# Stick-breaking sums from a softplus split in a high and a low part

### Which function is being tuned?

```python
z = einsum('bqhd,bshd->bhqs', qb, k) * scale
mask = kpos[None, :] < tpos[:, None]
log_keep = where(mask, log_sigmoid(-z), 0.0)            
after = cumsum(log_keep, axis=3, reverse=True) - log_keep
a = where(mask, exp(log_sigmoid(z) + after), 0.0)
o = einsum('bhqs,bshd->bqhd', a, v)
```

### Which lines change?

The softplus of a head is split in an fp32r high part (ScalarE copy, into the place of `za`) and an fp32r low part (VectorE subtraction, in place of `sp`), in a new use of step 5, each in two pieces of 384 columns (tiles 2 and 3) and 896 columns (tiles 0 and 1). The sums are fp32r matmuls of both parts, and each later tile is accumulated by itself: 20 matmuls a head. The triangle and the minus ones are copied to fp32r once by GpSimd, whose additions of later tiles are gone.

```diff
+        def lower_r(at):
+            area = Area(at)
+            return [area.take_r(1, (NT - kt) * P)[:, 0, :] for kt in range(NT)]
...
+        za_at = A.at
         za, sp, aa = lower(A), lower(A), lower(A)
+        sp_hi, sp_lo = (lower_r(za_at + i * 10 * P) for i in range(2))
+        za_parts, sp_parts = ([a[:, 0:7 * P], a[:, 7 * P:10 * P]] for a in
+                              (arena_r[:, za_at:za_at + 10 * P], arena_r[:, za_at + 10 * P:za_at + 20 * P]))
+        sp_whole = [arena[:, za_at + 10 * P:za_at + 17 * P], arena[:, za_at + 17 * P:za_at + 20 * P]]
...
-        later1, later0 = A.take(P), A.take(2 * P)
+        sum_r = A.take_r(2, P)
...
             def sums(h, kt):
                 bank = banks["z", h, kt]
-                pe.wait_ge(*dve_made["sp", h, kt])
-                last = kt == NT - 1
-                mm(pe, from_kt(bank, kt), lhsT=cst("tri"), rhs=sp[kt], start=False, stop=last, skip_group_check=True,
-                   done=("r", h, kt) if last else None)
-                if not last:
-                    both = kt == NT - 2
-                    mm(pe, bank[:, (kt + 1) * P:(kt + 2) * P], lhsT=cst("nones"), rhs=sp[kt + 1][:, 0:P], start=False,
-                       stop=both, skip_group_check=True, done=("r", h, kt) if both else None)
-                    if not both:
-                        pe.wait_ge(*pool_made["later", h, kt])
-                        mm(pe, from_kt(bank, kt + 2), lhsT=cst("nones"), rhs=later1 if kt else later0, start=False,
-                           stop=True, skip_group_check=True, done=("r", h, kt))
+                if (h, kt) == (0, NT - 1):
+                    pe.wait_ge(*pool_made["sum_r"])
+                pe.wait_ge(*dve_made["sp lo", h, kt < 2])
+                for part, sp_part in enumerate((sp_hi, sp_lo)):
+                    last = part == 1 and kt == NT - 1
+                    mm(pe, from_kt(bank, kt), lhsT=sum_r[:, 0, :], rhs=sp_part[kt], start=False, stop=last,
+                       skip_group_check=True, done=("r", h, kt) if last else None)
+                    for later in range(kt + 1, NT):
+                        last = part == 1 and later == NT - 1
+                        mm(pe, from_kt(bank, later), lhsT=sum_r[:, 1, :], rhs=sp_part[later], start=False, stop=last,
+                           skip_group_check=True, done=("r", h, kt) if last else None)
...
                 if h:
-                    act.wait_ge(*dve_made["sp", h - 1, kt])
+                    act.wait_ge(*filled["r", h - 1, 0])
...
+                if h < SB and r == 5:
+                    for first in (2, 0):
+                        act.wait_ge(*dve_made["sp", h, first])
+                        act.activation(za_parts[first // 2], sp_whole[first // 2], ACT.Copy)\
+                           .then_inc(*act_made.mark(("sp hi", h, first)))
...
+                if h < SB and r == 5:
+                    for first in (2, 0):
+                        dve.wait_ge(*act_made["sp hi", h, first])
+                        dve.tensor_tensor(sp_parts[first // 2], sp_whole[first // 2], za_parts[first // 2], ALU.subtract)\
+                           .then_inc(*dve_made.mark(("sp lo", h, first == 0)))
...
         def pool_sb(pool):
-            for step in range(SB * STEPS + 4):
...
+            pool.tensor_copy(sum_r[:, 0, :], cst("tri")).then_inc(*pool_made.mark("tri_r"))
+            pool.tensor_copy(sum_r[:, 1, :], cst("nones")).then_inc(*pool_made.mark("sum_r"))
+            yield
```

### What did one profiled run look like?

The page is one execution under the profiler, slowest core; times in us unless marked ns, Lnnn a source line. Parts: engine busy times, 40 slices in busy tenths (PEclk is TensorE's granted clock), DMA queues, the critical chain, the costliest instruction groups (busy, mean ns, idle before and its releaser), DMA issues.

```text
span 2538.9 us, 31794 instructions
## 1 busy us (share of the span) xinstructions
PE 2432.1 (96%) x11990; PEld 1939.0 (76%) x11996; DVE 1405.5 (55%) x2366; ACT 1022.6 (40%) x1732; POOL 272.6 (11%) x260
## 2 busy tenths in 40 slices
PE   8998899999999999999999989999999899999998
PEld 7876787888877888878887756768788667677886
DVE  3555555655646666566365448847433459565333
ACT  3664653322334444433133335344322344444223
POOL 0000111000000000100000235202001133011001
PEclk9998899999999999999999999999999999999999
DMA  5211003433332111233334212101222211102321
GB/s 198 92 50 34 1 26 106 147 137 108 128 128 94 51 59 51 67 132 136 114 125 157 83 50 71 62 26 43 88 94 92 75 59 66 42 26 67 101 98 50
DMA packets 58038, 211.75 MB, mean 83 GB/s; under 512 B 6432, under 2 KB 6560, under 8 KB 57888
## 3 DMA queue, kind: packets, MB, share of 16 engines
q1 hardware_dynamic: 57456, 208.86, 23.9%
q10 hardware_dynamic: 432, 0.85, 0.1%
HBM read 207.60 MB, written 2.10 MB: 83 GB/s over the span
## 4 chain that ended last, share of the span: by engine, by line
PE 81%; DVE 8%; ACT 5%; issue 4%; DMA 1%; POOL 1%; SPq 0%; ACTq 0%; DVEq 0%; POOLq 0%
PE bank L446 73%; PE last_bank L446 5%; PE bank L456 3%; DVE arena L1088 2%; ACT wparts L531 1%; DMA ring<-weights_dram 1%; DVE wparts L535 1%; DVE arena L2170 1%; DVE arena L2172 1%; POOL rstd L590 0%; DVE hv L2651 0%; DVE small L781 0%; DVE hT L693 0%; ACT arena L1079 0%; DVE hv L685 0%
## 5 line engine op out<-in xcount | busy, mean ns | idle before, releaser
L446 PE MATMUL bank<-hT,wparts 128*128 128x512 f32 x5568 | 1353.7, 399 | 25.3 <-DVE wparts L535 12.1
L446 PEld LDWEIGHTS bank<-hT,wparts 128*128 128x128 f32 x5568 | 1040.6, 190 | 271.6 <-issue 25.3
L535 DVE TENSOR_TENSOR wparts<-ring,wparts 128x1024 fp32r<-128x1024 f32 x290 | 366.8, 1265 | 459.1 <-ACT wparts L531 458.9
L446 PE MATMUL bank<-arena_r,wparts 128*128 128x512 f32 x2400 | 569.0, 397 | 0.0
L446 PEld LDWEIGHTS bank<-arena_r,wparts 128*128 128x128 f32 x2400 | 452.5, 189 | 109.0
L531 ACT ACTIVATE wparts<-ring 128x1024 fp32r<-128x1024 f32 x332 | 348.4, 1049 | 194.5 <-PE bank L446 150.9
L769 ACT ACTIVATE arena<-bank,small 128x128 f32<-128x128 f32 (+3 forms) x192 | 101.1, 527 | 151.1 <-DVE small L781 150.2
L456 PE MATMUL bank<-cf_sb,arena 128*128 128x128 f32 (+1 forms) x816 | 131.0, 276 | 27.8 <-ACT arena L769 8.8
L446 PE MATMUL bank<-arena 128*128 128x64 f32 (+6 forms) x848 | 146.5, 319 | 0.5 <-issue 0.5
L781 DVE TENSOR_REDUCE small<-bank 128x1 f32<-128x128 f32 (+3 forms) x192 | 93.7, 488 | 72.9 <-PE bank L446 63.9
L535 POOL TENSOR_TENSOR wparts<-ring,wparts 128x1024 fp32r<-128x1024 f32 x42 | 100.0, 2383 | 241.4 <-ACT wparts L531 241.2
(11 more groups left out here) (265 smaller groups left out, 2101.1 us busy)
## 6 DMA issues: line engine op xcount, KB each, us to landing
ring<-weights_dram SPq DMA_DIRECT2D x388, 512.0 KB, 3.3
arena<-x_dram SPq DMA_DIRECT2D x4, 512.0 KB, 5.7
out_dram<-arena SPq DMA_DIRECT2D x4, 512.0 KB, 4.0
rot<-rot_dram SPq DMA_DIRECT2D x1, 512.0 KB, 10.7
rot<-rot_dram ACTq DMA_DIRECT2D x1, 512.0 KB, 3.3
cf_sb<-cf_dram SPq DMA_DIRECT2D x1, 416.0 KB, 8.9
cb_sb<-cb_dram SPq DMA_DIRECT2D x1, 264.0 KB, 9.9
vecs<-vec_dram ACTq DMA_DIRECT2D x1, 258.5 KB, 5.8
```

Source lines behind the costliest of these rows:

```text
L446: i = pe.matmul(*args, **kw)
L535: eng.tensor_tensor(wparts[:, slot, 1, :, :], ring[:, p % RAW, :, :], wparts[:, slot, 0, :, :].bitcast(F32), ALU.subtract)\
```

### What were the times without the change?

| | before |
|---|---|
| runs | 2538.59, 2539.31, 2543.59 us |
| profiled execution | 2540.68 us, span 2538.9 us |
| PE (TensorE) busy | 2432.1 us, 96% of the span |
| DVE (VectorE) busy | 1405.5 us, 55% |
| ACT (ScalarE) busy | 1022.6 us, 40% |
| POOL (GpSimd) busy | 272.6 us, 11% |
| PE's share of the chain that ended last | 81% |
| mean granted TensorE clock | 0.981 of full speed |

### What happened to the run time?

The kernel now needs 0.87% more time.

The changed kernel took 2562.03 us in the median of four runs (2557.2 to 2566.76); the kernel before took 2539.51 us beside it. The ratio is 1.0087, 95% interval 1.0075 to 1.0099: slower by 22.5 us, 0.9%. The profiled execution took 2562.01 us, its span is 2560.2 us. PE is busy 2444.8 us instead of 2432.1, POOL 262.3 instead of 272.6, DVE 1417.9 instead of 1405.5, ACT 1032.9 instead of 1022.6; the mean granted TensorE clock is 0.974 instead of 0.981.

What follows compares the result with a forecast made beforehand. The prediction took TensorE, kept full by projection panels, as the bound. 2539.3 us before, plus 2 for the new matmuls and 6 for waits on the longer chain, gave about 2547 us, range 2535 to 2559.

Steps and rivals of the forecast that it cites:

- the right side: Whole kernel: slower by over 0.2%, chance 0.55, against 0.33 for within 0.2% and 0.12 for faster.
- The mechanism: Chain from softplus to sums: the split's copies and subtractions lengthen it, and any new TensorE wait is added to the end.
- The wait of a head: TensorE before a head's sums: low part ready later than wanted, 0.75 us a head, +6 us in all.
- the one stretch it read: One head's stretch of 22 us, TensorE busy 21.14; low part at 142.1 us at the earliest, wanted at about 142.
- that fear: VectorE's queue: the evacuation TensorE already waited 0.86 us for and the weights' low parts come later, behind 1.5 us of subtractions.
- TensorE's own work: Sums of a head: 20 matmuls take 3.5 to 4.2 us against some 3.5; +0.2 a head, +2 us for eight.
- The 2535 us: Whole kernel, if the split fits wholly beside projection panels and the 20 matmuls pass at 0.17 us each: about 2535 us.

### Why the prediction named the right side and less than half of the loss

The main cause: TensorE, which sets the pace, now waits in its own queue for the low part of the softplus, 13.4 us in six of eight heads, and its granted clock falls behind four of these waits, which cost another 6.8 us in the profiled execution. The lower clock of the last two heads cost 3.8 us more; there the clock was low before the change too (0.77 to 0.92 between 200 and 300 us), and no run shows that the waits caused this part. Adding the split to the old sums and letting TensorE wait for it took 2558.35 us; the same kernel without that wait took 2539.59 us; the kernel before took 2539.44 us beside them.

- **The mechanism was right.** The prediction said that splitting the softplus would lengthen the chain from softplus to sums and that TensorE would wait at the sums. It does: with TensorE's wait taken out and all of the split's work left in, the kernel took 2539.59 us, as before the change.
- **The wait of a head was sized from one head (the step that failed).** The prediction put 0.75 us a head, 6 us in all, for the wait; it measured 13.4 us. It had taken the distance between softplus and sums from the one stretch it read, where the sums began 2.88 us after the start of the softplus. That was the second longest distance of the eight. In heads 0, 1, 2 and 4 of the kernel before it was 0.34 to 1.00 us: TensorE took the softplus almost as soon as it was made, and nearly all of the delay became idle time. In the changed kernel the distance is 2.45 to 4.98 us in the seven heads ahead of the last. The head that the prediction had read grew no wait at all.
- **What stands in the queue between was left out of the wait.** In the first head the panel split, 1.04 us on ScalarE and 1.23 us on VectorE, runs between the softplus and its split; in the second head three operations of a rotary embedding (rope) on VectorE do (0.68, 0.68 and 0.69 us). The third and the fifth head, as short of room and with nothing between, wait 1.9 and 2.4 us, these two 3.1 and 3.2 us. The Trainium skill (TensorE: Matmul & The Clock Gate, "Architectural detail: the array is 16× 32×32, not 1× 128×128") says that ScalarE and VectorE take their queues strictly in order; the trace agrees, the subtraction of the second head has its high part at 105.39 us and starts only at 107.54 us, as the last rope operation (106.93 us, 0.69 long) ends. The prediction feared the reverse, that the split would hold up evacuations and panel splits; with the split there but not waited for, the kernel lost nothing, so that fear was wrong.
- **The clock was not in the sum at all (the second step that failed).** The prediction counted a wait as its own length and put the clock at nothing without a reason. In the trace the granted clock fell behind the waits of heads 0, 1, 2 and 4 to 0.50, the lower of its two levels, 1.2 instead of 2.4 GHz, and each fall cost 1.7 us of matmul time: six panel matmuls took 2.87 us where the same had taken 1.63. The Trainium skill (TensorE: Matmul & The Clock Gate, Part 1) tells of these two levels and says that the lower is the default, from which activity releases the engine; behind these four waits the trace agrees, with 0.60 to 0.65 of the full clock in windows of 4 us and 1.00 in the windows of the waits. It does not settle every fall: between 40 and 50 us the changed kernel had 0.87 where TensorE's records leave no idle time. Filling the four waits with useless matmuls held the clock at 1.00 from 66 to 200 us, and the kernel took 2553.46 us instead of 2562.03, 8.6 us less.
- **TensorE's own work went the other way.** The prediction added 2 us, since each of the 20 new matmuls loads weights and 0.21 us were taken for each, the pace of panel matmuls of 512 columns. Twelve of them, of 128 to 384 columns, took 1.8 us, 0.15 us each. The new sums without the split took 2537.95 us, a ratio of 0.9989 (0.9979 to 0.9998) to the kernel before, so the whole kernel is about 1.5 us shorter; in the trace each of the first six heads is 0.69 to 0.75 us shorter, where the prediction had 0.2 us more. So the right side was named although this term had the wrong sign. The 2535 us that it gave for matmuls of 0.17 us each doesn't follow from its own figures either: 20 of them take 3.4 us instead of 3.5, 0.8 us less for eight heads, which is about 2538.5 us.

In place of 2 us of matmuls and 6 us of waits stand a saving of 1.5 us or more, 13.4 us of waits, 6.8 us of clock behind four of them and 3.8 us of clock in the last two heads. One part stays open: in the profiled executions of the three kernels with the new sums (the changed one, the one without the split, the one with filled waits) the first softplus began 2.1 to 5.9 us later than before, with a lower clock ahead of it, and in those with the old sums it began within 0.1 us of before. Whether that is the change or chance was not tried; the kernel without the split was not slower even so.

### What carries over to other kernels?

Before an operation is put into a chain that feeds the engine that sets the pace, take the slack from the trace for every repetition of the pattern, as the distance from the producer's start to the consumer's, with what else stands in the producers' queues; one stretch with room says nothing about the others (2.88 us in the one read, 0.34 to 1.00 us in four others). A split for cheaper matmuls is free only where its low part is ready when TensorE arrives: here the matmuls gained about 1.5 us over the whole kernel, and the wait, added to the old sums, cost 18.8. Price a wait of TensorE with the matmuls that run behind it at the lower clock, not with its length alone.

### What was not expected of the hardware?

- Behind waits of 1.91 to 3.22 us on TensorE the granted clock fell to half, for a cost of 1.7 us each. But it fell behind four of four such waits in the heads 0 to 4 of one profile and behind two of four in that of the kernel with the old sums, where waits of 2.14 and 2.69 us left it at 1.00. And it fell once, at about 48 us in the changed kernel, where TensorE's records show no idle time. So the length of a wait does not by itself tell its loss through the clock. The four runs of the changed kernel spread from 2557.2 us, with a mean granted clock of 0.977, to 2566.8 us, with 0.973.
- Loads of weights shown at 0.19 us each overlap when they follow one another: twelve fp32r matmuls of 128 to 384 columns, each with its own load, took 1.8 us, 0.15 us each, and 1.44 us, 0.12 us each, in the kernel without the split, where no low part is waited for; a record of the old float32 sums took 0.16 us.
